# Normalised rows in two PSUM banks for whole units, and the mixing work of units 1 to 3 in four banks

### Which function is being tuned?

```
for l in range(DEPTH):                                   # 2
    h = rms_norm(x, norm_mix[l]); cols = h @ w_in[l]
    mixed = concat(diff_attention(cols_a), s5_mixer(cols_b), rwkv7_mixer(cols_c))
    x = x + mixed @ w_out[l]
    x = x + peer_ffn(rms_norm(x, norm_ffn[l]), peer_w_q[l], peer_sub_keys[l], peer_u[l], peer_v[l])

def peer_ffn(hb, ...):
    s = einsum('thmd,hmkd->thmk', (hb @ w_q).reshape(T, 8, 2, 128), sub_keys)
    top_s, top_i = top_k(s, 16)                          # then the best 16 of 16 x 16 pairs
    expert, gate = ..., softmax(best_s)
    act = gelu(einsum('thkd,td->thk', u_tab[expert], hb))
    return einsum('thk,thkd->td', gate * act, v_tab[expert])
```

### Which lines change?

`normed` is copied into PSUM by ScalarE (`normed_copied`) in every unit: banks 6 and 7 for the first 20 rows of unit 0, banks 2 and 3 for the rest of unit 0 and for units 1 and 2, banks 0 and 1 for unit 3. All dots read the copy. The copy of a later unit waits until the last dot of the unit before is done. The work that runs beside the rows of units 0 to 2 (mixing, keys and queries of units 1 to 3) keeps to banks 0, 1, 4 and 5: results that lay over four banks in half banks lie in two whole ones, some pairs of products that had banks of their own share one and wait for each other, and a few steps change places. The cut diff:

```diff
-            return bank[3 + m if n else (4, 3)[m]][:, at:at + 2 * kv * len(pairs)].rearrange("p (a k) -> p a k", k=kv)
+            return bank[4 + m if n else (4, 3)[m]][:, at:at + 2 * kv * len(pairs)].rearrange("p (a k) -> p a k", k=kv)
...
-            return (quad(6), quad(7)) if n == 0 else ((quad(3), quad(4)), (quad(2), quad(5)))[hf]
+            return (quad(6), quad(7)) if n == 0 else (quad(4), quad(5))
...
-            return ((2, 3), (4, 5)) if n else ((2, 5), (6, 7))
+            return ((4, 5), (1, 1)) if n else ((2, 5), (6, 7))
...
+        def level_banks(n, k):
+
+            return ((k - 1) % 2, k % 2, (k - 1) % 2) if n else (0, 1, 2)
+
+        def solve_bank(n):
+
+            return 1 if n else 2
+
+        def state_bank(n):
+
+            return 0 if n else 2
...
-        hb_psum = {0: bank_all[:, 6:8, :], UNITS - 1: bank_all[:, 0:2, :]}
-        HB_COPIES = {0: 2, UNITS - 1: 4}
+        HB_BANKS = ((6, LEAD), (2, ROWS)), ((2, ROWS),), ((2, ROWS),), ((0, ROWS),)
+        HB_COPY = {(0, 0): 0, (0, 1): 1, (1, 0): 2, (2, 0): 3, (3, 0): 4}
...
-        def dot_in_psum(n, q):
-
-            return n == UNITS - 1 or n == 0 and q < LEAD
+        def hb_copy(n, q):
+
+            return int(n == 0 and q >= LEAD)
+
+        def hb_view(n, i):
+
+            b0 = HB_BANKS[n][i][0]
+            return bank_all[:, b0:b0 + 2, :]
...
-            def normed_copied(n):
+            def normed_copied(n, c=0):
 
                 act.wait_ge(f_h, n + 1)
+                if n:
+                    row_used(act, ROWS * (n - 1) + max(DOTS_AT))
                 for i in range(2):
-                    A_(hb_psum[n][:, i, :], normed[:, n % 2, 512 * i:512 * i + 512], ACT.Copy).then_inc(hb_ok, 1)
+                    A_(hb_view(n, c)[:, i, :], normed[:, n % 2, 512 * i:512 * i + 512], ACT.Copy).then_inc(hb_ok, 1)
...
-                if n == UNITS - 1:
-                    normed_copied(n)
+                normed_copied(n, int(n == 0))
...
-                if t == 0 and n:
-                    key_columns(0)
-                    key_columns(1)
                 act.wait_ge(x_mid, 3 * n + 1)
                 own(A_(work[:, 0:D_MODEL], x[:, t, :], ACT.Square, accum_out=small_p[:, 0:1]))
                 A_(small_p[:, 1:2], small_p[:, 0:1], ACT.Sqrt, bias=eps[:, 0:1], scale=1.0 / D_MODEL).then_inc(f_sd, 1)
                 if n == 0:
                     key_columns(0)
                 elif t == 0:
-                    key_columns(2)
-                    key_columns(3)
+                    for i in range(4):
+                        key_columns(i)
...
-                hb, t = normed[:, n % 2, :], n % TILES
+                t = n % TILES
...
-                        if kind == 0 and dot_in_psum(n, q):
-                            if q == 0:
-                                dve.wait_ge(hb_ok, HB_COPIES[n])
-                            ins = stt(row2, row2, 1.0, hb_psum[n], ALU.mult, ALU.mult, accum_out=dots[:, slot:slot + 1])
-                        elif kind == 0:
-                            ins = stt(row, row, 1.0, hb, ALU.mult, ALU.mult, accum_out=dots[:, slot:slot + 1])
+                        if kind == 0:
+                            c = hb_copy(n, q)
+                            if q == c * LEAD:
+                                dve.wait_ge(hb_ok, 2 * HB_COPY[n, c] + 2)
+                            ins = stt(row2, row2, 1.0, hb_view(n, c), ALU.mult, ALU.mult, accum_out=dots[:, slot:slot + 1])
...
+            def cleared(b):
+
+                none, ident4 = cum[:, 0, 0:1].broadcast_to([P, P]), ident[:, :].unsqueeze(1).broadcast_to([P, 4, P])
+                mm(quad(b), none, ident4, start=True, stop=False)
+
             def to_four(n, name, b0):
 
                 w, part = chunk(n, name).rearrange("p (k c) -> p k c", c=512), lower_half(name)
-                source = hb_cm if name in Q_NAMES else h_cm
+                if part == 0:
+                    cleared(b0)
                 for j in range(4):
                     for k in range(4):
-                        last = mm(bank[b0 + j][:, 0:P], w[:, k, P * j:P * j + P], source[:, 4 * part + k, :],
-                                  start=part == 0 and k == 0, stop=part == 1 and k == 3)
+                        last = mm(quad(b0)[:, j, :], w[:, k, P * j:P * j + P], hb_cm[:, 4 * part + k, :],
+                                  start=False, stop=part == 1 and j == 3 and k == 3)
                 last.then_inc(chunk_done, 1)
 
             def to_eight(n, name, b0):
                 w, part = chunk(n, name).rearrange("p (k c) -> p k c", c=1024), WIDE[name]
                 source = hb_cm if name in Q_NAMES else h_cm
                 if part == 0:
-                    none, ident2 = cum[:, 0, 0:1].broadcast_to([P, P]), ident[:, :].unsqueeze(1).broadcast_to([P, 2, P])
-                    for j in range(4):
-                        mm(bank[b0 + j][:, 0:2 * P].rearrange("p (a t) -> p a t", t=P), none, ident2, start=True, stop=False)
+                    for i in range(2):
+                        cleared(b0 + i)
                 for k in range(2):
                     for j in range(8):
-                        at = P * (j // 4)
-                        last = mm(bank[b0 + j % 4][:, at:at + P], w[:, k, P * j:P * j + P], source[:, 2 * part + k, :],
-                                  start=False, stop=part == 3 and k == 1 and j > 3)
+                        last = mm(quad(b0 + j // 4)[:, j % 4, :], w[:, k, P * j:P * j + P], source[:, 2 * part + k, :],
+                                  start=False, stop=part == 3 and k == 1 and j % 4 == 3)
                 last.then_inc(chunk_done, 1)
 
...
-                def s5_to_model(half_):
-
-                    if half_:
-                        pe.wait_ge(x_mid, 3 * n - 1)
-                    else:
-                        pe.wait_ge(mix_s, n + 1)
-                        pe.wait_ge(tok_ok, n + 1)
+                def s5_to_model():
+
+                    pe.wait_ge(mix_s, n + 1)
+                    pe.wait_ge(tok_ok, n + 1)
                     w = chunk(n, "out2").rearrange("p (k c) -> p k c", c=D_MODEL)
-                    for k in range(2):
-                        last = mm(bank[5][:, :], glu_o[:, k, :], w[:, k, 512 * half_:512 * half_ + 512], start=k == 0, stop=k == 1)
-                    last.then_inc(chunk_done if half_ else x_half, 1)
+                    for half_ in range(2):
+                        for k in range(2):
+                            last = mm(bank[4 + half_][:, :], glu_o[:, k, :], w[:, k, 512 * half_:512 * half_ + 512], start=k == 0, stop=k == 1)
+                        last.then_inc(chunk_done if half_ else x_half, 1)
...
+                    if n and hf:
+                        pe.wait_ge(z_ok, 2 * n + 1)
...
                 def outer_products():
 
                     nb, kb = mask_banks(n)
-                    pair_products(((nb, 0, "km", "al"), (nb, 2, "bm", "rp"), (kb, 0, "km", "rp"))).then_inc(mats_out, 1)
+                    if n == 0:
+                        pair_products(((nb, 0, "km", "al"), (nb, 2, "bm", "rp"), (kb, 0, "km", "rp"))).then_inc(mats_out, 1)
+                        return
+                    upper, lower = slice(0, 64), slice(64, P)
+                    products = [(nb[0], 0, "km", "al", upper), (nb[1], 0, "km", "al", lower), (nb[0], 2, "bm", "rp", upper), (nb[1], 2, "bm", "rp", lower)]
+                    products[2:2] = [(kb[0], mask_at(n, 0), "km", "rp", upper)]
+                    products.append((kb[1], mask_at(n, 1), "km", "rp", lower))
+                    for b, at, left, right, ps_ in products:
+                        if at == mask_at(n, 0) and b == kb[0]:
+                            pe.wait_ge(masked, n + 1)
+                        elif b == kb[1]:
+                            pe.wait_ge(mats_out, 2 * n)
+                        for pr in range(2):
+                            last = mm(quad(b)[:, at + pr, :], rw[left][ps_, pr, :], rw[right][ps_, pr, :], start=True, stop=True)
+                        if b == kb[0]:
+                            last.then_inc(mats_out, 1)
...
-                yield "bv"
-                s5_input(1)
                 yield "da4"
                 if n == TILES:
                     pe.wait_ge(tables_ok, 5)
                 to_rows(n, "da4", qkb[1])
+                yield "bv"
+                s5_input(1)
                 yield "da5"
                 to_rows(n, "da5", qkb[1])
...
-                        s5_to_model(1)
+                        score_pair(0)
+                    if k == 4:
+                        score_pair(1)
                     yield f"u{k}"
                     level_update(k)
                     if k == 1:
-                        s5_to_model(0)
-                        score_pair(0)
+                        s5_to_model()
                     if k == 3:
-                        score_pair(1)
                         turn_probs(0)
```

(107 more changed lines are left out.)

82 lines of the change are left out of this document (38 added, 44 removed), and 12 rows, old and new, of the table ROWS_BY.

### Where does the old version spend its time?

How to read it: one execution, slowest core, us unless ns; L and a number is a source line. 1 busy time by engine, 2 the same in 40 slices (tenths; PEclk the granted TensorE clock), 3 DMA queues, 4 the chain that set the end, 5 groups by cost and what they waited for, 6 DMA issues and landing times. The chain is left out here.

```text
span 1756.1 us, 18086 instructions
## 1 busy us (share of the span) xinstructions
PE 1356.5 (77%) x5530; PEld 781.8 (45%) x5530; DVE 1345.2 (77%) x3359; ACT 405.1 (23%) x984; POOL 1122.2 (64%) x1043
## 2 busy tenths in 40 slices
PE   7997896798888598878888697889668747656657
PEld 6676543355464453345464353445346312222212
DVE  8859799886797978987677889877578686677553
ACT  5432123233112131423220221323021211001000
POOL 1006676777767775777667776667477666667664
PEclk9998998889899798898989799889889879988889
DMA  8389999999999999998999999999899999999998
GB/s 268 129 270 357 370 405 363 397 365 343 402 402 399 368 404 397 355 384 309 380 403 404 377 404 406 398 355 337 327 375 407 392 370 350 376 381 379 370 367 324
DMA packets 202147, 639.62 MB, mean 364 GB/s; under 512 B 22666, under 2 KB 39940, under 8 KB 202052
## 3 DMA queue, kind: packets, MB, share of 16 engines
q0 software_dynamic: 147728, 537.72, 79.7%
q1 hardware_dynamic: 49628, 99.92, 15.6%
q10 hardware_dynamic: 4696, 0.83, 0.2%
HBM read 637.35 MB, written 1.05 MB: 364 GB/s over the span
## 5 line engine op out<-in xcount | busy, mean ns | idle before, releaser
L683 POOL DMA_INDIRECT arena<-in_peer_u_dram,expert x512 | 563.3, 1100 | 334.2 <-issue 145.0
L683 POOL DMA_INDIRECT arena<-in_peer_v_dram,expert x512 | 551.1, 1076 | 271.4 <-issue 137.5
L2785 PE MATMUL bank<-arena,diag 128*128 128x512 f32 x768 | 443.3, 661 | 202.9 <-DMA arena<-in_peer_v_dram,expert 79.8
L2066 DVE SCALAR_TENSOR_TENSOR arena<-arena,normed 128x1024 f32<-128x1024 f32 x364 | 435.2, 1225 | 57.4 <-DMA arena<-in_peer_u_dram,expert 36.5
L2788 PE MATMUL bank<-arena,diag 128*128 128x512 f32 x768 | 422.6, 634 | 0.7 <-issue 0.7
L2785 PEld LDWEIGHTS bank<-arena,diag 128*128 128x128 f32 x768 | 142.3, 207 | 390.3 <-issue 340.5
L2788 PEld LDWEIGHTS bank<-arena,diag 128*128 128x128 f32 x768 | 157.7, 205 | 208.9 <-issue 208.9
L2064 DVE SCALAR_TENSOR_TENSOR arena<-arena,bank 128x1024 f32<-128x1024 f32 x148 | 175.5, 1218 | 85.4 <-DMA arena<-in_peer_u_dram,expert 50.1
L1181 ACT ACTIVATE diag<-ident,weight 128x128 f32<-128x128 f32 x384 | 129.7, 392 | 276.5 <-DVE weight L2083 88.0
L2077 DVE SCALAR_TENSOR_TENSOR x<-arena,weight,x 128x1024 f32<-128x1024 f32 x96 | 123.5, 1287 | 17.0 <-DMA arena<-in_peer_v_dram,expert 12.4
L2147 PE MATMUL bank<-h_cm,wring 128*128 128x128 f32 x768 | 97.3, 286 | 10.1 <-issue 5.7
(11 more groups left out here) (500 smaller groups left out, 1553.4 us busy)
## 6 DMA issues: line engine op xcount, KB each, us to landing
wring<-in_w_in_dram SPq DMA_DIRECT2D x40, 1024.0 KB
wring<-in_peer_w_q_dram SPq DMA_DIRECT2D x25, 1024.0 KB
wring<-in_w_out_dram SPq DMA_DIRECT2D x16, 1024.0 KB
arena<-in_peer_u_dram,expert POOLq DMA_INDIRECT x512
arena<-in_peer_v_dram,expert POOLq DMA_INDIRECT x512
arena<-in_peer_w_q_dram SPq DMA_DIRECT2D x7, 1024.0 KB, 11.8
wring<-in_w_in_dram SPq DMA_DIRECT2D x4, 512.0 KB
x<-in_x_dram SPq DMA_DIRECT2D x2, 512.0 KB, 8.2
```

Source lines behind the costliest of these rows:

```text
L683: nc.gpsimd.indirect_dma_start(out=rows[g % RING], out_offset=None, in_=tables[kind], in_offset=bass.IndirectOffsetOnAxis(ap=expert[:, n % ...
L2066: ins = stt(row, row, 1.0, hb, ALU.mult, ALU.mult, accum_out=dots[:, slot:slot + 1])
L2785: half = mm(bank[6][:, :], d, row[:, 0:512], start=first, stop=end)
```

### What were the times without the change?

| quantity | value |
|---|---|
| time, median of 3 runs | 1745.49 us (1741.31 to 1745.89) |
| the profiled execution's own time | 1757.95 us |
| its span in the profile | 1756.1 us |
| mean granted TensorE clock | 0.888 |
| busy PE, DVE, POOL, ACT | 1356.5, 1345.2, 1122.2, 405.1 us |
| moved by DMA | 639.62 MB, mean 364 GB/s |
| row gathers, share of 16 engines' span | 537.72 MB, 79.7% |

### Did it help?

The edit cost 1.4% of the run time.

| | before | after |
|---|---|---|
| median of 10 runs | 1754.43 us | 1782.38 us |
| ratio, 95% interval | | 1.0145 (1.0102 to 1.0187) |
| profiled execution: own time | 1757.95 us | 1785.67 us |
| its span | 1756.1 us | 1783.8 us |
| mean granted TensorE clock | 0.888 | 0.887 |

The kernel became slower by 1.45%; the ratio leaves out slow executions, so it is not the quotient of the two medians. No engine has more to do in a way that would explain it: GpSimd is busy for 94.5 us less, the others within 10 us of before. The first view is the stretches of the gather line on GpSimd, cut at the first gather of each unit (length, busy time and count, clock, DMA share, GB/s), as in the earlier trace rows.

A forecast was written before the change was run, and what follows sets the result against it. The DMA rate was taken as the bound, with 74 us as the ceiling of gain. From 1,745 us, 25 were taken off for faster gather issue and 8 added for copy waits, giving 1,728 us, range 1,698 to 1,762.

The forecast's parts named there:

- GpSimd is held by dots that read two operands from SBUF: Gather issue in units 0 to 2: 1.14 us per gather against 0.95 in unit 3, where all dots read PSUM.
- The 0.19 us that were to be saved on each gather: GpSimd time removed from each of some 720 gathers, 138 us in all, of which little could be kept.
- The dots themselves stay as long: VectorE's dots were not to get shorter: 1,225 ns from SBUF, 1,218 from PSUM.
- Mixing in four banks costs nothing on the path: Some products wait for each other, counted as nothing: the next unit's expert numbers arrive with 16 rows still in flight.
- The copies at the unit boundaries cost about 8 us: VectorE's wait for the copy into PSUM, 11.1 us in unit 3, now also in units 1 and 2, about 4 each.
- A faster issue only refills the ring sooner: After each stall on a held row buffer, faster gathers refill sooner: 25 us gained, a third of a 74 us ceiling.
- The route by which a late kernel was foreseen: Mixing chain 10 us longer in units 0 to 2, boundaries 11 us, DMA returns 25: about 1,772 us; slower 0.27.

### Why was the prediction wrong?

The prediction was 1,728 us, with 1,698 to 1,762 as range; the kernel took 1,782, 1.45% more than before instead of 1% less.

- **GpSimd is held by dots that read two operands from SBUF: right.** With copies, waits and layout of the change but these dots back on SBUF a gather took 1,109 (u rows) and 1,068 ns (v rows); with the operand in PSUM 1,003 and 989. The 0.19 us that were to be saved on each gather of units 0 to 2 were 0.13 in the mean, 0.11 to 0.15 by unit: they fell to 1.00 to 1.02 us and not to the 0.95 of unit 3, where no mixing runs. The Trainium skill ("SBUF — State Buffer", section "Who interferes with whom") says that a VectorE instruction with two SBUF inputs contends with a GpSimd instruction that reads SBUF. The traces agree: the gather reads its row numbers (`expert`) from SBUF, and took 1.14 us in units 0 to 2 beside such dots and 1.01 us beside the others. The Trainium skill also infers there that writing a transfer's descriptors is not held by such an instruction; no run here separates the parts of a gather.
- **The dots themselves stay as long: right.** 1,218 ns after, 1,225 and 1,218 before.
- **Mixing in four banks costs nothing on the path: right.** With the layout alone the kernel took 1.0016 of before (0.9972 to 1.0060): no cost seen, though up to about 10 us lie within the interval.
- **The copies at the unit boundaries cost about 8 us: wrong, no such cost was seen.** Layout and copies together took 1.0018 of before (0.9984 to 1.0051), which alone would still allow 8 us; the trace decides. At units 1 and 2 the copy was done 6 and 10 us before the first dot; at unit 3 the wait was 7.7 us, 11.1 before.
- **"A faster issue only refills the ring sooner", worth 25 us: this is the step that failed.** It treats the row issue as a pure supply, which can be early at no cost. With layout and copies at 1.0018 and the whole change at 1.0145 to 1.0177, what was counted as a gain of 25 us was a loss of about 22 to 28. The early issue has a cost: with everything else as in the change, a memset of 0.13 us ahead of each gather, which moves an unblocked gather from every 1.32 us to every 1.42, turned a loss of 1.45 to 1.77% into a gain of 0.9% (0.9863 to 0.9957). With the memset ahead of every second gather, 1.38 us, the kernel was at 0.9988, and took 1,754 us on the chip on which the change took 1,786. **The main cause of the measured outcome is the faster issue of the row gathers.** The memset leaves the copies, the layout and the dots from PSUM as they are, so none of these makes the loss without the fast issue. The change saved 0.13 us on each gather and with that drove the issue to a pace at which the rest of the kernel ran worse: GpSimd was blocked by full buffers for 258 us instead of 132, TensorE was idle for 260 us instead of 235, and a unit took 422 to 430 us instead of 412 to 420.
- **The route by which a late kernel was foreseen is not what happened, though its size fits.** A longer mixing chain with shared banks and dear boundaries was to give 1,772 us, 27 over before; 28 were measured. That is luck: layout and copies, the two parts of this route, showed no cost that can be told from zero.

How the pace of issue reaches TensorE and VectorE is not shown. A smaller number of rows in flight does not cure it: with at most 12 rows ahead instead of 16 the kernel got slower still (1.0295), though that run also lost four buffers. It is not the time of the row transfers: from the end of a gather to the landing of its row the DMA records give, above the shortest, 3.1, 3.6 and 3.8 us in units 0 to 2 before and 3.6, 3.8 and 2.2 after, and TensorE waited less for transfers, 9 us in these units against 20. The clock is a small part at most: in units 0 to 2 it was granted 0.884 against 0.889, and of the 33 us by which they got longer TensorE was busy in 7; against the change with paced gathers it was busy for the same 1,019 us and idle for 40 more. What the traces do show is that TensorE pauses for 1 to 2 us at a time in the middle of chunks of weights in which nothing is waited for, 22.2 and 15.8 us in the change against 3.8 before and 7.4 with the gathers paced, and that over ten profiles it does so for 47 us in a thousand where 12 or more gathers start in 15 us and not at all where 8 or fewer do. This may hold a part of the 28 us lost; kernels that lost nothing had up to 15.3 us of it. The supply of instructions to the engine is one candidate that no run tests. The Trainium skill ("Runtime: NRT & Kernel Launch", section "Instruction fetch mechanics") says that each engine's instructions are refilled in blocks of 16 KiB by a DMA queue of its own, mostly hidden. The profile lists 45 packets and 0.74 MB of such a queue in both kernels. Around the pauses at 510 to 519 us in the change its packets started at 500.4 and 534.7 us, none between, and no run here shows that TensorE waited for one. The step from the pace of issue to the late engines stays open, as does why 1.42 us is better than the 1.46 of the kernel before: the kernel before with the memset, at 1.59, was 1.13% slower.

### What carries over to other kernels?

A faster producer in a kernel of engines in fixed order is not free by default: where it shares the DMA engines with everything else, measure the time with the producer slowed by a tenth of a microsecond before giving up on a change that sped it up. Here the change lost 1.45% as it was and gained 0.9% once it was paced. And where a change has parts (a layout, copies, another operand), build each part alone: here the two parts feared as costs, the layout and the copies, showed no cost, and the part counted as the gain made the loss.

### What did the runs show of the hardware?

- An indirect gather of 128 rows on GpSimd takes 0.93 us at least. In units 0 to 2, where VectorE runs 128 x 1,024 float32 dots beside it, its mean is 1.14 us with both operands of the dots in SBUF and 1.01 us with one in PSUM. VectorE loses nothing in either case (1,224 and 1,218 ns a dot).
- A memset of 128 x 24 floats that GpSimd waits for ahead of a gather takes 0.13 us, but moves the gathers only 0.10 us apart in the undisturbed case (from 1.24 to 1.34 us), since it takes the place of part of the 0.30 us between two gathers.
- TensorE can pause for 1 to 2 us again and again in the middle of a chunk of products without a wait, taking 17.5 us for 64 matmul instructions that otherwise take 7.3, here while the gathers came at their full rate of one in 1.24 us. With gathers 1.34 us apart or more such pauses were fewer (7.4 us in sum) but not gone.
